# A hybrid decoder step on one core: tokens turned in two halves, gate products set among the layer norm's parts, residual rows loaded in six parts

## The chip, the cores and the metric

The kernel is one program on one core of a Trainium2 chip. A core has a matrix engine (PE, with its weight loads shown apart as PEld), a vector engine (DVE), a scalar engine (ACT), a general engine (POOL) and a queue engine for loads (SP); ACT and POOL can issue loads too. Engines run side by side and wait for each other by semaphores. The metric is device time in microseconds, of the slowest core, here the only one. Less is better.

## What is computed

One layer for 512 prompt tokens and 32 sample tokens (8 sequences of 4), width 2048, all in float32:

```
xn = rmsnorm(x) * g_mix
xr, yr, ca, cb, ga, gb = split(xn @ w_in)          # 1024 x4, 2048 x2 columns
xc = causal_dwconv(xr, width 4)
r, i = sigmoid(xc_heads @ w_r + b_r), sigmoid(xc_heads @ w_i + b_i)
h  = scan(a = exp(-8 softplus(-lam) r), b = sqrt(1 - a^2) (i * xc))
branch_a = (h * gelu(yr)) @ w_a
dc = causal_dwconv(ca * sigmoid(cb), width 31)
branch_b = silu(layernorm(dc) * ln_g + ln_b) @ w_b
merged = sigmoid(ga) * branch_a + sigmoid(gb) * branch_b
x  = x + merged @ w_out                             # the residual rows are x
x  = x + peer(rmsnorm(x) * g_ffn)                   # 8 heads, top 16 of 16384 experts: rows of u_tab, v_tab
y  = rmsnorm(x) * g_final                           # and the new states
```

## The kernel before

Tokens stand in five tiles `xt[:, t, :]` of 128 rows (tile 4 holds the 32 sample tokens). SP loads the sample tile, then tiles 0 to 3, then the first weights. ACT issues the 12 parameter loads into `rows` (76 rows of 1024), squares the five tiles one by one with a sum, and takes one root for all (`root`). DVE scales the five tiles. PE turns tokens to channels (`tokens_to_channels_all`): for each of 16 channel blocks five transposes into one of four PSUM buffers; ACT copies a rounded high part `xh` from it, DVE the difference `xl`. PE then turns the convolution states and the keys, and after `staged_read` the products begin.

The first stage of products (`product3`, eight turns of a loop) makes the four 1024-wide parts of `w_in` from `xh`, `xl` and two-part weights. DVE and ACT do convolutions, scan and gates beside it.

The gate stage works on group A (the last prompt tile and the samples, 160 columns) and later on group B (384 columns). Output columns come in pairs of 128. A pair is four products: gate a and gate b from whole tokens `xp` (`xh + xl`, 16 blocks deep, weights in four slots of 512 KB), branch a from `ha` (slots 0 and 1) and branch b from `silu` (slots 2 and 3). ACT takes a sigmoid of each gate (`a_gate`, `b_gate`), DVE multiplies and adds (`merge`). In front of branch b of a group stands its layer norm: PE sums (`norm_mean`), DVE centres, ACT squares, PE sums again (`norm_squares`), ACT takes the root (`norm_root`), DVE scales, ACT makes `silu`. For group A the order of the first three pairs is written out on PE, and the norm of group B is threaded into pairs 1 and 2; pairs 3 to 7 run in a loop in steady order. SP is one queue of waits and loads in program order: each slot is loaded again once the product that read it is done (`w_used`, `ga_done` and so on).

Once all of `xp` is made (`xp_ready`), POOL loads the residual rows `xa` of group A: 1 MB of prompt rows and four copies of the 256 KB of sample rows. Behind pair 7 come the output product, the residual, queries, scores, and then the expert rows, which fill the rest of the program.

Of the kernel before, what the change touches and what calls it, by code (L numbers as in the profile page):

```python
# [26 lines left out]
ALU = mybir.AluOpType  # L27
# [29 lines left out]
PAIR = ((0, 1), (2, 3))  # L57
NA, NBT = P + TS, 3 * P
COLS = (slice(NBT, T), slice(0, NBT))
WIDTH = (NA, NBT)  # L60
TILES = (slice(0, 2), slice(2, 5))
UNITS_A = HEADS + 2
# [124 lines left out]
def hybrid_step(nc, x_prompt, x_sample, state_rnn_conv, state_rnn_h, state_cm_conv, g_mix, w_in,  # L187
# [15 lines left out]
    with ExitStack() as ctx:  # L203
# [33 lines left out]
        junk = region(0, D)  # L237
# [4 lines left out]
        o_h = o_2 + 9216  # L242
        reg_h = region(o_h, 2 * CC * T + CC * E_N)
# [214 lines left out]
        def _(sp):  # L458
            sp.dma_start(xt[0:TS, NT - 1, :], xs_rows).then_inc(x_in[NT - 1], 16)
            for t in range(NT - 1):  # L460
                sp.dma_start(xt[:, t, :], x_prompt[0, t * P:(t + 1) * P, :]).then_inc(x_in[t], 16)
# [23 lines left out]
            sp.wait_ge(ca_done, CC + 1)  # L485
            sp.wait_ge(cb_done, CC + 1)
# [16 lines left out]

            def branch_weights(g, freed):
                branch_pieces(0, g, freed)
                with sp.Fori(1, PAIRS) as i:
                    row, used = i * 2 + (DC * g + 1), i * 8 + 8 * PAIRS * g
                    branch_pieces(i, g, ((w_used, used), (ba_done, row), (w_used, used + 1), (bb_done, row)))
# [29 lines left out]
            branch_weights(0, ((w_used, 1), (ba_done, 1), (w_used, 1), (bb_done, 1)))  # L538
# [46 lines left out]
        def _(pool):  # L585
# [118 lines left out]
        def _(act):  # L704
# [3 lines left out]
            for r, src in [(R_WR, w_rconv[0]), (R_BR, b_rconv), (R_BRG, b_r), (R_BIG, b_i), (R_LAM, lam),  # L708
                           (R_WC, w_cconv[0]), (R_BC, b_cconv), (R_LNG, ln_g), (R_LNB, ln_b),
                           (R_GM, g_mix.rearrange("l (a n) -> (l a) n", n=CH)),  # L710
                           (R_SRC, state_rnn_conv.rearrange("l b j n -> (l b j) n")), (R_SH, state_rnn_h[0])]:
                act.dma_start(rows[r:r + src.shape[0], :], src).then_inc(rows_in, 16)
# [7 lines left out]
            def root(n, tiles=slice(0, NT)):  # L720
                act.wait_ge(ssq_ready, (2 * NT if n > 1 else 0) + tiles.stop)
# [1208 lines left out]
```

## Time and profile before

| | us |
|---|---|
| median of 3 runs (3812.41 to 3819.88) | 3816.64 |
| profiled execution, its own time | 3814.8 |
| its span | 3813.0 |
| PE busy in the span | 3052.9 (80%) |
| DVE busy | 2567.2 (67%) |
| ACT busy | 677.0 (18%) |
| POOL busy | 1379.1 (36%) |
| first input product starts | 57.42 |
| last input product ends | 462.3 |
| merge of the third pair of group A starts | 584.9 |

Busy shares are means over stages that differ, so the table alone tells little: a change of one stage is read in that stage. In the rows below a timeline row gives start, duration, engine, line, operation, its operands and the number of instructions drawn together; a bracket is the idle time before it and what ended that. A product in float32 is recorded as two instructions. The granted clock is a share of 2.4 GHz.

### The profile page before, as it was taken

The page shows a single profiled execution, that of the slowest core. Times are in us where ns is not written, and L with a number is a line of the kernel's source. Part 1 is how long each engine was busy: PE and PEld are TensorE (multiplying, and loading weights), DVE is VectorE, ACT ScalarE, POOL GpSimd, SP SyncE. Part 2 cuts the span into 40 slices and gives each one's busy share as a digit, 9 for nine tenths or more (in the row PEclk, how much of TensorE's full clock was granted, in tenths as well). Part 3 has the DMA queues.
Part 4 walks back from the last instruction along what each step waited for, and adds up shares of the span by engine and source line. Part 5 has one row for each costly group of instructions (what it writes and reads, how often), then busy time and mean ns, then how long its engine had stood idle before and what let it go on. Part 6 is the DMA issues. An engine that isn't in the chain of part 4 may idle for free.

```text
span 3813.0 us, 34681 instructions
## 1 busy us (share of the span) xinstructions
PE 3052.9 (80%) x11870; PEld 1936.5 (51%) x11870; DVE 2567.2 (67%) x3500; ACT 677.0 (18%) x1424; POOL 1379.1 (36%) x876
## 2 busy tenths in 40 slices
PE   6999989988999997989245545555278899999993
PEld 6999979986555554555111212222153334444441
DVE  3788831035677776767888888888875656665657
ACT  4444321011000000111000002555440000000000
POOL 2000000003344333324356666666522234433344
PEclk9999999988999998999677767877589999999996
DMA  4222257769999998989789999999859999999998
GB/s 123 86 85 85 89 182 241 238 209 348 346 385 387 377 385 313 380 326 347 264 366 422 422 421 419 414 421 394 315 200 356 381 416 422 421 421 421 421 422 347
DMA packets 389493, 1240.86 MB, mean 325 GB/s; under 512 B 22545, under 2 KB 263185, under 8 KB 263855
## 3 DMA queue, kind: packets, MB, share of 16 engines
q0 software_dynamic: 120720, 876.60, 56.7%
q1 hardware_dynamic: 258944, 356.03, 26.8%
q10 hardware_dynamic: 9711, 6.81, 0.6%
q8 instruction: 56, 0.92, 0.1%
q14 instruction: 62, 0.51, 0.0%
HBM read 1230.29 MB, written 9.90 MB: 325 GB/s over the span
## 4 chain that ended last, share of the span: by engine, by line
DMA 39%; PE 24%; DVE 19%; issue 11%; POOL 5%; ACT 1%; DVEq 0%; ACTq 0%; POOLq 0%; SPq 0%
DMA region<-in_v_tab_dram,region 28%; PE ps L1665 11%; DMA region<-in_u_tab_dram,region 8%; POOL region L612 5%; DVE region L1493 5%; DVE region L1439 4%; PE ps L1648 3%; PE ps L1650 3%; PE ps L1649 3%; DVE region L1430 2%; DMA region<-in_w_q_dram 1%; DVE region L1376 1%; DVE region L1373 1%; PE ps L1843 1%; DVE region L1375 1%
## 5 line engine op out<-in xcount | busy, mean ns | idle before, releaser
L612 POOL DMA_INDIRECT region<-in_u_tab_dram,region x544 | 862.7, 1586 | 1452.3 <-DVE region L1430 577.5
L1665 PE MATMUL ps<-region,region 128*128 128x160 f32 (+1 forms) x5120 | 1210.8, 399 | 73.0 <-DMA region<-in_w_q_dram 17.4
L1665 PEld LDWEIGHTS ps<-region,region 128*128 128x128 f32 x5120 | 852.6, 194 | 423.1 <-issue 38.1
L1493 DVE SCALAR_TENSOR_TENSOR region<-region,region 128x2048 f32<-128x2048 f32 x384 | 871.6, 2288 | 130.7 <-DMA region<-in_u_tab_dram,region 129.9
L1895 PE MATMUL ps<-region,region 128*128 128x512 f32 x2048 | 892.9, 598 | 34.5 <-DMA region<-in_v_tab_dram 33.7
L1439 DVE SCALAR_TENSOR_TENSOR region<-region,region,region 128x2048 f32<-128x2048 f32 x224 | 526.7, 2351 | 533.6 <-DMA region<-in_v_tab_dram,region 524.1
L1843 PE MATMUL ps<-region,region 128*128 128x512 f32 x512 | 357.3, 863 | 400.9 <-DMA region<-in_v_tab_dram,region 381.8
L1895 PEld LDWEIGHTS ps<-region,region 128*128 128x128 f32 x2048 | 390.3, 191 | 536.4 <-issue 484.5
L612 POOL DMA_INDIRECT region<-in_v_tab_dram,region x288 | 478.1, 1660 | 418.8 <-DVE region L1439 342.0
L1843 PEld LDWEIGHTS ps<-region,region 128*128 128x128 f32 x512 | 138.3, 283 | 605.4 <-issue 579.4
L1430 DVE SCALAR_TENSOR_TENSOR region<-region,region 128x2048 f32<-128x2048 f32 x160 | 363.3, 2286 | 20.9 <-DMA region<-in_u_tab_dram,region 20.6
L1648 PE MATMUL ps<-region,region 128*128 128x272 f32 x1024 | 297.4, 290 | 0.0
L1650 PE MATMUL ps<-region,region 128*128 128x272 f32 x1024 | 296.4, 289 | 0.0
L1649 PE MATMUL ps<-region,region 128*128 128x272 f32 x1024 | 294.8, 288 | 0.0
L962 ACT ACTIVATE region<-region 128x16 f32<-128x16 f32 x34 | 7.4, 217 | 1252.0 <-DVE region L1493 972.7
L1649 PEld LDWEIGHTS ps<-region,region 128*128 128x128 f32 x1024 | 193.1, 189 | 0.0
L1648 PEld LDWEIGHTS ps<-region,region 128*128 128x128 f32 x1024 | 192.7, 188 | 0.0
L1650 PEld LDWEIGHTS ps<-region,region 128*128 128x128 f32 x1024 | 192.6, 188 | 0.0
L1256 DVE SCALAR_TENSOR_TENSOR region<-region,region,region 128x512 f32<-128x512 f32 (+1 forms) x232 | 156.8, 748 | 0.0
L1865 PE MATMUL ps<-region,region 128*128 128x128 f32 x512 | 83.7, 320 | 75.3 <-ACT region L1020 51.6
L630 POOL DMA_DIRECT2D region<-in_x_prompt_dram x1 | 0.6, 576 | 388.6 <-DVE region L1311 388.6
L1865 PEld LDWEIGHTS ps<-region,region 128*128 128x128 f32 x512 | 77.0, 229 | 93.4 <-issue 88.4
(240 smaller groups left out, 1754.4 us busy)
## 6 DMA issues: line engine op xcount, KB each, us to landing
region<-in_v_tab_dram SPq DMA_DIRECT2D x128, 1024.0 KB
region<-in_w_in_dram SPq DMA_DIRECT2D x192, 512.0 KB
region<-in_w_out_dram SPq DMA_DIRECT2D x64, 512.0 KB
region<-in_w_q_dram SPq DMA_DIRECT2D x64, 512.0 KB
region<-in_w_a_dram SPq DMA_DIRECT2D x32, 512.0 KB
region<-in_w_b_dram SPq DMA_DIRECT2D x32, 512.0 KB
region<-in_u_tab_dram,region POOLq DMA_INDIRECT x544, 11.4
region<-in_x_prompt_dram SPq DMA_DIRECT2D x7, 1024.0 KB, 14.9
```

The source lines that it names most:

```text
L612: pool.indirect_dma_start(out=slot, out_offset=None, in_=rows_ap, in_offset=bass.IndirectOffsetOnAxis(ap=idx[:, k:k + 1], axis=0)).then_in ...
L1256: mark(stt(out=run, in0=glupad[:, k:k + TP], scalar=tap(k), in1=run, op0=ALU.mult, op1=ALU.add))
L1430: stt(out=u_a[s], in0=u_a[s], scalar=1.0, in1=xn_tile(u), op0=ALU.mult, op1=ALU.mult, accum_out=dots[u % 2][:, p % TOPK:p % TOPK + 1]).the ...
L1439: stt(out=total, in0=v_a[s], scalar=w_all[:, e:e + 1], in1=total, op0=ALU.mult, op1=ALU.add).then_inc(v_added, 1)
L1493: stt(out=u_b[s], in0=u_b[s], scalar=1.0, in1=xn_tile(UNITS_A + u), op0=ALU.mult, op1=ALU.mult, accum_out=dots[u % 2][:, k:k + 1]).then_in ...
L1648: mm(halves[j][:, a, :], hi, xh[:, k, h], start=(k == 0), stop=False)
L1649: mm(halves[j][:, a, :], hi, xl[:, k, h], start=False, stop=False)
L1650: last = mm(halves[j][:, a, :], lo, xh[:, k, h], start=False, stop=(k == DC - 1))
L1665: last = mm(outs[n][:, 0:WIDTH[g]], wide[s][:, q, n * P:(n + 1) * P], rhs(k), start=(k == 0), stop=(k == n_k - 1))
L1843: last = mm(acc[0][:, b * 512:(b + 1) * 512], diag[:, m % ND, :], v_a[n % SLOTS_V][:, b * 512:(b + 1) * 512], start=first, stop=last_row)
L1865: last = mm(bank(4 + n % 4)[:, q * P:(q + 1) * P], one_b[n % 2][:, q, :], one_a[n % 2][:, q, :], start=True, stop=True)
L1895: last = mm(acc[n][:, b * 512:(b + 1) * 512], w, v_t[s][:, b * 512:(b + 1) * 512], start=(c == 0), stop=False)
```

## The change

At the start, SP loads tile 0, then seven one-row parameters, each written as 16 pieces of 64 numbers, then tiles 1 to 3 and the samples, and waits for tile 2 before the first weights. ACT issues the other six parameter loads, with the 31 rows of `w_cconv` split into 16 and 15. The Sqrt table is loaded ahead of the squares. Tokens are turned in two halves: tiles 0 and 1 (256 columns), then tiles 2, 3 and the samples (288 columns), with squares, root and scaling of the second half set among the copies of the first. State and key blocks wait for their own PSUM buffer only.

In the gate stage, whole tokens of group A are made in four quarters, the first ahead of the last chunk's unit, and gate a of pair 0 follows quarter by quarter. The first three pairs of group A have a new written order on PE, with loads to match on SP (`first_branches`), in which pairs 1 and 2 take slots 2, 3, 0, 1. POOL loads the residual rows in six parts, each behind a branch a of pairs 2 to 5.

```diff
@@ sync
+            sp.dma_start(xt[:, 0, :], x_prompt[0, 0:P, :]).then_inc(x_in[0], 16)
+            for r, src in [(R_BR, b_rconv), (R_BRG, b_r), (R_BIG, b_i), (R_LAM, lam), (R_BC, b_cconv),
+                           (R_LNG, ln_g), (R_LNB, ln_b)]:
+                sp.dma_start(rows[r:r + 1, :].rearrange("o (a n) -> o a n", a=16),
+                             src.rearrange("o (a n) -> o a n", a=16)).then_inc(rows_in, 16)
+            for t in range(1, NT - 1):
+                sp.dma_start(xt[:, t, :], x_prompt[0, t * P:(t + 1) * P, :]).then_inc(x_in[t], 16)
             sp.dma_start(xt[0:TS, NT - 1, :], xs_rows).then_inc(x_in[NT - 1], 16)
-            for t in range(NT - 1):
-                sp.dma_start(xt[:, t, :], x_prompt[0, t * P:(t + 1) * P, :]).then_inc(x_in[t], 16)
+            sp.wait_ge(x_in[2], 16)
...
-            sp.wait_ge(ca_done, CC + 1)
-            sp.wait_ge(cb_done, CC + 1)
...
+            def first_branches():
+                a, b, turn = 4 * CH, 4 * CH + D, (2, 3, 0, 1)
+                columns_at(w_in_v, a, PAIR[0] + PAIR[1], ((half_used[0], 2 * CC + 1), (ca_done, CC + 1),
+                                                          (half_used[1], 2 * CC + 1), (cb_done, CC + 1)))
+                columns_at(w_in_v, b, PAIR[0] + PAIR[1], ((w_used, 2), (w_used, 3), (w_used, 4), (ga_done, 3)))
+                columns_at(w_a_v, 0, PAIR[0], ((w_used, 5), (w_used, 6)))
+                columns_at(w_in_v, a + 2 * P, turn, ((w_used, 7), (gb_done, 3), (w_used, 8), (ba_done, 3)))
+                columns_at(w_in_v, b + 2 * P, turn, ((w_used, 9), (w_used, 10), (w_used, 11), (ga_done, 5)))
...
@@ gpsimd
-            pool.wait_ge(xp_ready, 5)
-            pool.dma_start(xa[:, 0, :], x_prompt[0, NBT:TP, :]).then_inc(x_again, 16)
+            pool.wait_ge(xp_ready, 8)
+            for n in range(2):
+                pool.wait_ge(ba_done, 2 * (n + 3) + 1)
+                half = slice(n * CH, (n + 1) * CH)
+                pool.dma_start(xa[:, 0, half], x_prompt[0, NBT:TP, half]).then_inc(x_again, 16)
             for g in range(4):
+                pool.wait_ge(ba_done, 2 * (g // 2 + 5) + 1)
                 pool.dma_start(xa[g * TS:(g + 1) * TS, 1, :], xs_rows).then_inc(x_again, 16)
@@ scalar
+            for r, src in [(R_WC, w_cconv[0, 0:16]), (R_WC + 16, w_cconv[0, 16:CW]),
+                           (R_SRC, state_rnn_conv.rearrange("l b j n -> (l b j) n")), (R_SH, state_rnn_h[0]),
+                           (R_WR, w_rconv[0]), (R_GM, g_mix.rearrange("l (a n) -> (l a) n", n=CH))]:
...
+            nc.scalar.activation(small[:, 66:67], ones[:, 0:1], ACT.Sqrt)
+            square(0, 0)
+            square(1, 1)
+            root(slice(0, 2))
...
+            square(2, 2)
+            for half in range(2):
+                for k in range(DC):
+                    act.wait_ge(xT_done, half * DC + k + 1)
+                    nc.scalar.activation(xh[:, k, FIRST[half]], ps[:, k % 4, 0:WIDE[half]], ACT.Copy,
+                                         scale=par[:, k % CC, R_GM + k // CC:R_GM + k // CC + 1]).then_inc(xT_act, 1)
+                    if half == 0 and k == 1:
+                        square(3, 3)
+                    if half == 0 and k == 5:
+                        square(4, NT - 1)
+                        root(slice(2, NT))
+                    if half == 1 and k == 3:
+                        high(PAIR[0], 0)
...
@@ vector
+            tokens_scaled(0)
+            tokens_scaled(1)
+            for half in range(2):
+                for k in range(DC):
...
+                    if half == 0 and k in (9, 11, 13):
+                        tokens_scaled({9: 2, 11: 3, 13: NT - 1}[k])
...
-            recurrence_and_unit(CC - 1)
-
-
+            recurrence(CC - 1)
             dve.wait_ge(cb_done, CC + 1)
-            tt(xp[:, :, COLS[0]], xh_f[:, :, COLS[0]], xl_f[:, :, COLS[0]], ALU.add).then_inc(xp_ready, 1)
+            first_tile_whole(0)
+            unit(CC - 1)
+            step.before(1)
+            for q in range(1, 4):
+                first_tile_whole(q)
@@ tensor
+            product_pair((bank(0), bank(1)), ALL, u, 0, xp_of(0), w_used,
+                         lambda k: (xp_ready, k // 4 + 1)).then_inc(ga_done, 2)
...
+            product_pair(banks(0), PAIR[1], u + 3, 0, xp_of(0), w_used, late=u + 2, pieces=4)
+            pe.wait_ge(dc_ready, CC)
+            norm_mean(0)
+            product_pair(banks(0), PAIR[0], u + 3, 0, xp_of(0), w_used, pieces=4, done=2).then_inc(ga_done, 2)
             pe.wait_ge(mean_read, 1)
             norm_squares(0)
+            product_pair(banks(1), turned_slots, u + 4, 0, xp_of(0), w_used, late=u + 3).then_inc(gb_done, 2)
             pe.wait_ge(sd_ready, 1)
+            product_pair(banks(3), PAIR[1], u + 4, 0, silu_of(0), w_used, lambda k: (silu_ready, k + 1)).then_inc(bb_done, 2)
+            branch_a(0, 1)
             pe.wait_ge(merged_ready, 4)
             norm_mean(1)
```

PE, before, from the transposes of the extracts on. `region_53` to `region_56` are weight slots 0 to 3, `region_58` is `xp`, the first `region_61` is `ex` or `dc`, then `ha`, `region_67` is `silu`:

```order
L1752 MATMUL ps<-region_121,region_61 98x128 x8
L1733 MATMUL ps<-region_61,region_121 128x160 x8
L1665 MATMUL ps<-region_61,region_53 128x160 x8
L1665 MATMUL ps<-region_61,region_54 128x160 x8
L1740 MATMUL ps<-region_59,region_121 128x160 x8
L1665 MATMUL ps<-region_67,region_55 128x160 x8
L1665 MATMUL ps<-region_67,region_56 128x160 x8
L1665 MATMUL ps<-region_58,region_53 128x160 x8
```

Mean, branch a, squares and branch b of pair 0 follow each other, with no gate product between them. PE, after, from branch a of pair 0 on (`xp` is `region_57` here; mean is L1800, squares L1807):

```order
L1732 MATMUL ps<-region_61,region_53 128x160 x8
L1732 MATMUL ps<-region_61,region_54 128x160 x8
L1732 MATMUL ps<-region_57,region_55 128x160 x8
L1732 MATMUL ps<-region_57,region_56 128x160 x8
L1800 MATMUL ps<-region_61,region_121 128x160 x8
L1732 MATMUL ps<-region_57,region_53 128x160 x8
L1732 MATMUL ps<-region_57,region_54 128x160 x8
L1807 MATMUL ps<-region_58,region_121 128x160 x8
L1732 MATMUL ps<-region_57,region_55 128x160 x8
L1732 MATMUL ps<-region_57,region_56 128x160 x8
```

Half of pair 1's gate a now stands ahead of the mean, its other half between mean and squares, and its gate b behind the squares; the extracts' transposes have moved up between gate a and gate b of pair 0.

SP, before, at the program's start:

```order
L459 DMA region_60<-in_x_sample_dram 32x2048
L461 DMA region_60<-in_x_prompt_dram 128x2048 x4
L477 UNCONDITIONAL_BRANCH
L477 ISA
L468 ISA
L468 DMA region_53<-in_w_in_dram 128x8x128
```

SP, after, at the same place:

```order
L461 DMA region_59<-in_x_prompt_dram 128x2048
L464 DMA region_58<-in_b_rconv_dram 1x1024
L464 DMA region_58<-in_b_r_dram 1x1024
L464 DMA region_58<-in_b_i_dram 1x1024
L464 DMA region_58<-in_lam_dram 1x1024
L464 DMA region_58<-in_b_cconv_dram 1x1024
L464 DMA region_58<-in_ln_g_dram 1x1024
L464 DMA region_58<-in_ln_b_dram 1x1024
L467 DMA region_59<-in_x_prompt_dram 128x2048 x3
L468 DMA region_59<-in_x_sample_dram 32x2048
```

Seven parameter rows stand between tile 0 and tile 1, and the sample tile is last.

## Rows read from the trace of the kernel before

**Rows 1.** Windows: busy of PE, PEld, DVE, ACT, POOL (instructions); clock, DMA share, GB/s

```profile
0.00:57.40 57.40, 28.21 (x120) 21.66 (x121) 18.59 (x23) 29.70 (x38) 10.56 (x26) 1.00 0.53 158
57.40:462.30 404.90, 404.90 (x3139) 397.06 (x3137) 307.53 (x508) 169.80 (x207) 24.85 (x12) 1.00 0.28 80
462.30:506.70 44.40, 31.39 (x201) 30.15 (x201) 38.29 (x61) 8.65 (x19) 1.98 (x4) 0.90 0.55 169
506.70:529.80 23.10, 18.82 (x97) 18.56 (x98) 2.63 (x11) 4.04 (x9) 0.59 (x2) 0.75 0.77 250
584.90:733.00 148.10, 148.10 (x1094) 148.10 (x1093) 10.45 (x36) 7.15 (x26) 0.00 (x0) 1.00 0.79 242
```

**Rows 2.** Timeline of all engines, 0 to 60 us

```profile
1.22 1.94 SPq L461 DMA_DIRECT2D region<-in_x_prompt_dram  x4
...
18.79 1.91 ACT L729 ACTIVATE region<-region 128x2048 f32<-128x2048 f32 x1 [1.96 <-DMA region<-in_x_prompt_dram]
...
20.80 1.28 ACT L722 ACT_TABLE_LOAD   x1
...
22.66 6.06 DVE L1144 TENSOR_SCALAR region<-region,region 128x2048 f32<-128x2048 f32 x5
...
23.44 1.25 PE L1586 MATMUL ps<-region,region 76*128 76x76 f32 x8 [23.44 <-DMA region<-in_state_rnn_h_dram]
...
28.77 1.12 PE L1597 MATMUL ps<-region,region 128*128 128x128 f32 x4 [4.08 <-DVE region L1144]
...
30.06 1.12 PE L1597 MATMUL ps<-region,region 128*128 128x128 f32 x4
...
34.85 2.51 ACT L743 ACTIVATE region<-ps,region 128x544 fp32r<-128x544 f32 x4
...
35.57 2.86 DVE L1149 SCALAR_TENSOR_TENSOR region<-ps,region,region 128x544 fp32r<-128x544 f32 x4 [2.59 <-ACT region L743]
...
51.10 3.44 PE L1627 MATMUL ps<-region,region 120*128 120x120 f32 x16 [1.67 <-ACT region L743]
...
57.42 0.37 PE L1648 MATMUL ps<-region,region 128*128 128x272 f32 x1
```

**Rows 3.** Loads of the prompt tiles, from issue to landing

```profile
DMA to landing us min/median/max: 5.7/10.5/16.1
```

**Rows 4.** DMA queues, 0 to 60 us: ACT's queue; packets, bytes, share

```profile
q10 hardware_dynamic: 110, 0.31, 1.5%
```

**Rows 5.** Timeline of PE, 462 to 735 us

```profile
467.25 19.11 PE L1665 MATMUL ps<-region,region 128*128 128x160 f32 x128 [4.89 <-DVE region L1281]
...
490.48 1.69 PE L1752 MATMUL ps<-region,region 128*98 128x128 f32 x8 [4.12 <-DVE region L1264]
...
499.56 0.71 PE L1740 MATMUL ps<-region,region 128*128 128x160 f32 x4
...
502.54 0.81 PE L1740 MATMUL ps<-region,region 128*128 128x160 f32 x4 [0.22 <-ACT region L827]
...
506.70 11.14 PE L1665 MATMUL ps<-region,region 128*128 128x160 f32 x64 [3.36 <-ACT region L837]
...
522.12 7.62 PE L1665 MATMUL ps<-region,region 128*128 128x160 f32 x32 [4.27 <-DMA region<-in_w_in_dram]
...
529.58 5.32 PE L1733 MATMUL ps<-region,region 128*128 128x384 f32 x16
...
561.20 6.21 PE L1740 MATMUL ps<-region,region 128*128 128x384 f32 x16
...
567.24 165.34 PE L1665 MATMUL ps<-region,region 128*128 128x160 f32 x1216
```

**Rows 6.** Timeline of DVE, gate stage

```profile
464.38 2.82 DVE L1281 TENSOR_TENSOR region<-region,region 128x2560 f32<-128x2560 f32 x1
...
584.90 0.33 DVE L1305 TENSOR_TENSOR region<-ps,region 128x160 f32<-128x160 f32 x1 [4.02 <-PE ps L1665]
```

More of the change, by code:

```diff
@@ L718, in high, with square @@
                     nc.scalar.activation(whi[s], wraw[s], ACT.Copy).then_inc(hi_ready[s], 1)
-            def root(n, tiles=slice(0, NT)):
-                act.wait_ge(ssq_ready, (2 * NT if n > 1 else 0) + tiles.stop)
-                nc.scalar.activation(rstd[:, tiles], ssq[:, tiles], ACT.Sqrt, bias=eps, scale=1.0 / D).then_inc(rms_sqrt, 1)
-            act.wait_ge(const_ready, 1)
-            for n, t in enumerate((NT - 1, 0, 1, 2, 3)):
+            def square(n, t):
                 rows_t = slice(0, TS if t == NT - 1 else P)
@@ L730, in _, with root @@
                                      accum_out=ssq[rows_t, t:t + 1]).then_inc(ssq_ready, 1)
-            root(1)
+            def root(tiles):
+                act.wait_ge(ssq_ready, tiles.stop)
+                nc.scalar.activation(rstd[:, tiles], ssq[:, tiles], ACT.Sqrt, bias=eps, scale=1.0 / D).then_inc(rms_sqrt, 1)
+            act.wait_ge(const_ready, 1)
+            nc.scalar.activation(small[:, 66:67], ones[:, 0:1], ACT.Sqrt)
+            square(0, 0)
+            square(1, 1)
+            root(slice(0, 2))
             act.wait_ge(stagedT, 1)
@@ L812, in a_gate @@
                 act.wait_ge(merged_ready, row + 1)
-                nc.scalar.activation(sg[row % 2][0][:, 0:n], bank(4 * (row % 2))[:, 0:n], ACT.Sigmoid).then_inc(sga_ready, 1)
+                nc.scalar.activation(sg[row % 2][0][:, 0:n], bank(row if row < 2 else 4 * (row % 2))[:, 0:n], ACT.Sigmoid).then_inc(sga_ready, 1)
             def b_gate(g, m):
@@ L1558, in _ @@
                     dve.wait_ge(gfin_in, 16)
-                    normalised(slice(0, 2), 4, 0)
+                    normalised(slice(0, 2), 5, 0)
                 if r == ROWS_1 + V_LAG:
@@ L1653, in product3, with product_pair @@
                 return last
-            def product_pair(outs, s0, pieces, use, g, rhs, used, ready=None):
-                n_k = 4 * pieces
-                for s in range(s0, s0 + pieces):
-                    pe.wait_ge(w_landed[s], use * 16 + 16)
+            def product_pair(outs, slots, use, g, rhs, used, ready=None, late=None, pieces=None, done=0):
+                n_k = 4 * (pieces or len(slots))
+                for m, s in enumerate(slots):
+                    pe.wait_ge(w_landed[s], (use if late is None or s in PAIR[0] else late) * 16 + 16)
                     for q in range(4):
-                        k = (s - s0) * 4 + q
+                        k = (done + m) * 4 + q
                         if ready is not None:
```

156 lines of the change are left out of this document (86 added, 70 removed).

## The prediction

> **What bounds the kernel now.** I read the windows by stage first, then the timeline of the matrix engine (PE) where it waits: a bracket behind a row is the idle time before it and what ended it. The windows [rows 1] show PE busy for 28.2 of the first 57.4 us, in which tokens are loaded, normalised and turned, and all the time from 57.4 to 462.3 (404.9 of 404.9 us): input products, which the change does not reorder. From 462.3 two stretches, of 44.4 and 23.1 us, have PE busy only 31.4 and 18.8 us, at granted clocks of 0.90 and 0.75 (1 is 2.4 GHz; these are means of 2.4 and 1.2). From 584.9 on PE is full again (148.1 of 148.1 us). Everything after is fed by this chain: routing needs the gated product, the table rows need routing, and no load in that later part starts at a fixed time. So what the first 57 us and the stretch from 462 to 585 lose or gain should arrive at the end unchanged. The change touches just these two.
>
> **Start, before.** The reader is to follow one line [rows 2]: the last token tile's square starts at 18.79, after a wait of 1.96 for its load; after square, a table load of 1.28 and root the vector engine scales five tiles from 22.66 in 6.06 (1.21 each); PE turns channels from 28.77, one per (30.06 - 28.77) = 1.29 us; 16 state and 16 key blocks follow from 51.10, and the first product starts at 57.42. The two last steps take 57.42 - 51.10 = 6.3 us.
>
> **Start, after.** Only tiles 0 and 1 have to be squared before the first half is turned. The Sqrt table is loaded ahead and leaves the line. Where tile 1 lands decides. Loads from issue to landing take 5.7 for tile 0 (issued at 1.22: lands 6.9) and at most 16.1 (tile 3, issued near 2.6: 18.7) [rows 3], so a 1 MB tile costs (18.7 - 6.9) / 3 = 3.9 us. With no sample tile ahead of it tile 0 lands near 6. Tile 1 has seven row loads ahead of it in the same queue. An issue took 1.94 / 4 = 0.49 [rows 2], so it is issued by 1.2 + 7 x 0.49 = 4.6, and 5.7 later, the least a tile took, is 10.3; behind tile 0 alone it would be 6 + 3.9 = 9.9. I take 10.5; the ends are 8.1 (there when its square can start) and 9.9 + 3.4 = 13.3 (both in full). Square 2.1 (1.91 and its read-out), root 0.3, reciprocal 0.2, two scalings 2.4: PE starts to turn at 15.5 instead of 28.8.
>
> That is not the gain, because the second half waits for the rest: the scalar engine has to fit parameter copies 0.7, three squares (3 x 2.1) and a root between its copies, and the vector engine three scalings (3.6) between its differences. One copy of 544 columns took 2.51 / 4 = 0.63 [rows 2]; a difference 2.86 / 4 = 0.72; for 256 columns I estimate 0.35 and 0.41. Line: root of two tiles done 12.9; copies, 13.6; tile 2, there 3.9 behind tile 1, at 14.4: 16.5; two pieces, 17.2; tile 3, by the same step at 18.3, somewhat before with fewer rows beside it, say 17.5: 19.6; four pieces 21.0; sample tile 23.1; root 23.4. Then four differences 1.7, reciprocal 0.2, three scalings 3.6 with four differences between them 1.7, hand-overs 0.5: the second half starts at 31.1. It has three blocks per channel instead of five: 1.29 less two blocks of 1.12 / 4 = 0.28 is 0.73, say 0.77, x 16 = 12.3, end 43.4. Its state and key blocks no longer wait for the last difference; + 6.3 = 49.7. Gain 57.4 - 49.7 = 7.7. Bounds: 10 if tile 1 is there at 8.1, 5 if it comes at 13.3.
>
> The parameter rows are a condition of the first half: the scalar engine's copies need them, and their last load was waited for until 23.4 [rows 2]. The "16 pieces" are not in the program: SP's order shows each row as 1x1024, one run. What has changed is the 31-row load, now 16 and 15 rows, and seven rows that left the scalar queue. Twelve loads by 23.4 is 1.95 a load; the six left are there by 11.7, and turned (1.25 [rows 2]) by 12.95, just when the root is done. The ends are 6, behind tile 0, and 23.4.
>
> That queue carried 110 packets for 76 rows [rows 4], so 34 were not rows. The Trainium skill, page "DMA: Bandwidth & Descriptors", section "Why a DMA increments its semaphore by 16 and not by 1", says that a load runs on the largest number of DMA engines up to 16 that divides its outer dimension, and that each of them posts one count: 31 rows on one engine, 16 on 16, an unsplit row on one. By that rule the counts are 4 + 7 x 1 + 1 + 2 + 12 + 8 = 34, and the trace agrees. By it, too, the seven single rows now stand ahead of tile 1 on one engine, which pushes tile 1 toward 13.3 and the sum toward 3790; by the landings alone it is the sum below.
>
> **Gate stage.** In the full stretch 1216 records take 165.34 us [rows 5]: 0.136 each, so a gate product (64 records) 8.70 and a branch product (32) 4.35. Up to the end of the third pair PE has six of each, 52.2 + 26.1; transposes of the extracts 1.7; means 16 x 0.136 = 2.2 and 5.3; squares, paced by the scalar engine, 3.8 (499.56 to 503.35) and 6.2 [rows 5]. Sum 97.5. It took from 462.3 to 584.9 (where the merge of that pair starts [rows 6]) 122.6. The 25.1 between are waits of 4.9, 4.3, 4.1 and 3.4 [rows 5], together 16.7, and 8.4 of the same work done slower: 19.11 for two gates instead of 17.4; 11.14 for 64 records instead of 8.7; 7.62 for 32 instead of 4.35 [rows 5], with granted clocks down to 0.75 in that stretch [rows 1].
>
> After, the order is followed wait by wait. The 4.9 was for one addition of all 16 channels (2.82 [rows 6]); now PE starts behind a quarter of it: 0.85. The weights of slots 0 to 2 are asked for before the last input product ends, since SP no longer waits for that end. The 4.1 was for the long convolution, which ends just before the transposes at 490.48. PE now has gate a, transposes, gate b, branch a and half a gate in front: 463.2 + 8.7 + 1.7 + 8.7 + 4.35 + 4.35 = 491.0, so nothing is left. Behind the mean comes the other half gate, behind the squares gate b of pair 1 (8.7), which covers root, scaling and silu, for whose first piece PE waited 3.4. One new wait: branch a of pair 1 needs the merge of pair 0, which needs branch b just before it: three additions of 0.33, 1.0. Queued behind it on PE is all of pair 1. The 4.3 for weights goes, since each slot is freed at least three quarters of a gate before it is read, as in the full stretch, where that lead suffices. So 97.5 + 0.85 + 1.0 = 99.3, 23.3 less than 122.6. I charge 1 for work that goes slower after the small waits: 8.4 over 16.7 us of waits is 0.5 per us waited (ends 0 and 3).
>
> **Residual rows.** 2 MB were issued in one go once whole tokens were done, and were in flight ahead of the weights for which PE waited 4.3 [rows 5]. Now six loads come behind branch a of pairs 2 to 5, in the full stretch with its DMA share of 0.79 [rows 1]. What hides them is the lead of three quarters of a gate. Nothing: 0; at the old price, 4.3 + 3.3 for 2 MB, 7.6. I take 0.5, as four bursts of a quarter each.
>
> **Sum.** 7.7 + 23.3 - 1 - 0.5 = 29.5 off the profiled execution's own 3814.8 (its span is 3813.0): 3785.3. The median of the three runs, 3816.64, is 1.8 above that execution, so on their scale 3787.
>
> **Rivals.**
> - The rows land late. If packets of seven single rows and six loads still queue on one engine until 23.4, the scalar engine's copies start behind their turning at 24.7 and not at 12.9; less 1.1 of waits for tiles that are then gone, the product starts at 60.4. The start loses 3, the gate stage keeps 21.8: 3816.6 - 18.8 = 3798. For it: 1x1024 in the order. Against: the 31-row line is broken.
> - The new order runs ahead of its weights. SP is one queue of waits in program order, and the slots of pair 1 are taken in turned order. Three waits of 4.3 are 13: 3787 + 13 = 3800. Against: no piece has less lead than in the full stretch.
> - The gain is given back, because a later stage waits for something that does not move: 3816. For it: later DMA waits fill most of the chain. Against: each of those loads waits for routing.
> - Slower: the residual loads. Place: the full stretch, where PE has no idle time. Price: each of the six makes PE miss a weight piece, 4.3 of wait and 3.3 of slow product, 6 x 7.6 = 45.6 against a gain of 30.0: 3816.6 + 15.6 = 3832. It decides once a load holds a piece up by more than its lead of 6.5 us less its own flight. Against: before, 7.6 was the price of all 2 MB at once.
>
> **How the numbers follow.** Forecast 0.72, rows late 0.10, weights late 0.10, given back 0.04, slower 0.04. Measurements of this kernel cannot tell 0.2% (7.6 us) from no change. The first three are faster by more: 0.92; given back is the same, 0.04; the last 0.04. The forecast's own bounds (start 5 to 10, clock 0 to 3, residual 0 to 7.6, all seldom together) give 3780 to 3797 or so; with some us for the spread of the runs, 3812 to 3820, and with the two rivals near 3799 at its upper end, 8 in 10 is 3777 to 3801.
>
> **What would show it.** Right: first product near 50; PE from the last input product to the merge of the third pair near 99 us, with no wait over 1.5; extracts' transposes before gate b; no wait in the 148 us after. Wrong: transposes of the parameter rows after 13; PE waits on weight loads in pair 1, or behind 557 where residual halves are issued; an end that moved by less than the first product and the third pair did together.

## The result: 12.5 us less, where 29.5 were forecast

The changed kernel takes 3804.14 us (median of 8 runs, 3801.36 to 3808.24) against 3816.65 for the kernel before (8 runs): a ratio of 0.9969, 95% interval 0.9959 to 0.9979, so 8 to 16 us less. A later set of times gave 3806.15 against 3814.75, ratio 0.9977 (0.9965 to 0.9990). The forecast was 3787, with a range of 3777 to 3801. The sign was right; the time lies outside the range, and the gain is under half of what was forecast.

The profiled execution of the changed kernel has a span of 3804.9 us and took 3806.7 itself. Its windows by stage, with the columns of [rows 1]:

```profile
0.00:49.57 49.57, 27.53 (x120) 18.52 (x121) 21.07 (x40) 30.92 (x55) 10.56 (x26) 1.00 0.62 183
49.57:454.50 404.93, 404.93 (x3139) 397.04 (x3137) 307.64 (x508) 170.18 (x208) 24.86 (x12) 1.00 0.29 84
454.50:500.00 45.50, 43.85 (x319) 43.14 (x319) 39.79 (x68) 11.40 (x25) 0.00 (x0) 1.00 0.66 203
500.00:515.00 15.00, 10.90 (x63) 10.69 (x62) 1.44 (x5) 2.18 (x5) 0.00 (x0) 0.78 0.63 206
515.00:558.80 43.80, 43.72 (x273) 38.18 (x272) 12.70 (x25) 13.78 (x24) 0.57 (x1) 1.00 0.58 177
558.80:714.20 155.40, 149.67 (x1088) 148.94 (x1087) 10.36 (x35) 7.61 (x26) 2.78 (x6) 0.99 0.81 241
```

The reader is to see three things. The start is 57.42 - 49.57 = 7.85 us shorter, and the input products take 404.93 us as before. The gate stage is dense except from 500 to 515, where PE is busy 10.9 of 15 us at a granted clock of 0.78. And the stretch behind it, which in the kernel before had PE busy for 148.1 of 148.1 us, now has 5.7 us of idle time.

The start, from the timeline of all engines (start, duration, engine and line; the bracket is the idle time before and what ended it), answers to [rows 2]:

```profile
10.65 1.25 PE L1649 MATMUL ps<-region,region 76*128 76x76 f32 x8 [10.65 <-DMA region<-in_g_mix_dram]
11.45 1.91 ACT L758 ACTIVATE region<-region 128x2048 f32<-128x2048 f32 x1 [3.11 <-DMA region<-in_x_prompt_dram]
...
14.02 2.48 DVE L1187 TENSOR_SCALAR region<-region,region 128x2048 f32<-128x2048 f32 x2
...
16.56 2.89 PE L1661 MATMUL ps<-region,region 128*128 128x128 f32 x12 [4.66 <-DVE region L1187]
...
31.23 0.69 PE L1661 MATMUL ps<-region,region 128*128 128x128 f32 x2 [2.44 <-DVE region L1187]
...
45.05 3.02 PE L1692 MATMUL ps<-region,region 120*128 120x120 f32 x16
...
49.57 0.37 PE L1715 MATMUL ps<-region,region 128*128 128x272 f32 x1
```

Parameter rows are turned at 10.65, tile 1 is squared at 11.45, PE starts to turn at 16.56, the second half at 31.23, and the first product stands at 49.57. The forecast said 12.95, 10.5, 15.5, 31.1 and 49.7.

The gate stage and what follows, PE's timeline (answers to [rows 5]):

```profile
455.51 8.93 PE L1732 MATMUL ps<-region,region 128*128 128x160 f32 x64 [1.01 <-DVE region L1325]
464.28 1.04 PE L1817 MATMUL ps<-region,region 128*98 128x128 f32 x8
...
509.99 7.09 PE L1732 MATMUL ps<-region,region 128*128 128x160 f32 x32 [4.10 <-DMA region<-in_w_a_dram]
...
587.41 26.35 PE L1732 MATMUL ps<-region,region 128*128 128x160 f32 x192 [0.44 <-DMA region<-in_w_in_dram]
615.72 26.35 PE L1732 MATMUL ps<-region,region 128*128 128x160 f32 x192 [1.96 <-DMA region<-in_w_in_dram]
645.40 69.01 PE L1732 MATMUL ps<-region,region 128*128 128x160 f32 x496 [3.33 <-DMA region<-in_w_in_dram]
```

The waits for the whole-token sum, the long convolution and the silu [rows 5] are gone or cut to 1.01. In their place stand waits for weights: 4.10 before branch a of pair 1, whose 32 products then take 7.09 instead of 4.35, and three in pairs 4 to 6. The other requests in flight there are the residual loads. POOL's timeline:

```profile
554.94 0.57 POOL L664 DMA_DIRECT2D region<-in_x_prompt_dram  x1 [446.60 <-PE ps L1732]
580.75 0.55 POOL L664 DMA_DIRECT2D region<-in_x_prompt_dram  x1 [25.24 <-PE ps L1732]
607.53 1.01 POOL L667 DMA_DIRECT2D region<-in_x_sample_dram  x2 [26.23 <-PE ps L1732]
635.84 0.97 POOL L667 DMA_DIRECT2D region<-in_x_sample_dram  x2 [27.30 <-PE ps L1732]
```

Each of the three waits ends 6.7 to 9.6 us behind one of the last three of these issues.

Where the gain stands along the program is read from the start of the same DVE instruction in both traces:

| instruction | before | after | earlier by |
|---|---|---|---|
| (PE) first input product | 57.4 | 49.6 | 7.9 |
| merge of the third pair ([rows 6], 558.82 after) | 584.9 | 558.8 | 26.1 |
| first add of a residual row | 732.9 | 714.7 | 18.2 |
| first dot row of the experts | 851.9 | 834.9 | 17.0 |
| last dot row | 1893.7 | 1885.3 | 8.5 |
| end | 3813.0 | 3804.9 | 8.1 |

So in these two executions 26.1 us were won by 559, 8 went while the residual rows arrived, and 10 more behind that, where the instructions are the same in both kernels. (The medians differ by 12.5 at the end, these two traces by 8.1.)

### The profile page after: what moved, and what is told of

Read it like the earlier page. It is cut to its first block, busy times and chain, and to the rows that moved or that the text cites. A ratio compares the mean times of both kernels' runs of the same rounds, so it can differ in the third digit from the quotient of the medians.

```text
span 3804.9 us, 34655 instructions
## 1 busy us (share of the span) xinstructions
PE 3044.7 (80%) x11870; PEld 1927.3 (51%) x11870; DVE 2569.7 (68%) x3520; ACT 678.5 (18%) x1441; POOL 1375.0 (36%) x877
## 4 chain that ended last, share of the span: by engine, by line
DMA 39%; PE 24%; DVE 19%; issue 11%; POOL 5%; ACT 1%; DVEq 0%; ACTq 0%; SPq 0%; POOLq 0%
DMA region<-in_v_tab_dram,region 29%; PE ps L1732 10%; DMA region<-in_u_tab_dram,region 8%; DVE region L1556 6%; POOL region L643 5%; DVE region L1502 4%; PE ps L1715 3%; PE ps L1717 3%; PE ps L1716 3%; DVE region L1493 2%; DMA region<-in_w_in_dram 1%; DMA region<-in_w_q_dram 1%; DVE region L1439 1%; DVE region L1436 1%; DVE region L1438 1%
## 5 line engine op out<-in xcount | busy, mean ns | idle before, releaser
L1493 DVE SCALAR_TENSOR_TENSOR region<-region,region 128x2048 f32<-128x2048 f32 x160 | 363.2, 2286 | 19.2 <-DMA region<-in_u_tab_dram,region 19.0
## 6 DMA issues: line engine op xcount, KB each, us to landing
region<-in_u_tab_dram,region POOLq DMA_INDIRECT x544, 11.5
region<-in_x_prompt_dram SPq DMA_DIRECT2D x7, 1024.0 KB, 13.8
```

The costliest lines, as they stand in the source:

```text
L1493: stt(out=u_a[s], in0=u_a[s], scalar=1.0, in1=xn_tile(u), op0=ALU.mult, op1=ALU.mult, accum_out=dots[u % 2][:, p % TOPK:p % TOPK + 1]).the ...
```

## The experiments

Two theories are tested first. **Transfers:** the weights are late in pairs 4 to 6 because of the residual loads, and in pair 1 because of ACT's output copies. Its rival: the weights are late by their own order. **Carry:** what the first residual add has won reaches the end. Its rival: a part is given back beside the expert rows.

### The parts apart, and a pure delay

start_only is the kernel before with the new start alone; gates_only has the new gate order and residual loads alone, with the start of before. Each is the diff of the change, cut to one part.

> The kernel before with the new start alone: tokens turned in two halves, the parameter rows' new order on SP and ACT. The gate stage and the residual loads are those of before. All theories: first input product near 49.6 us instead of 57.4, so 7.8 us early, and the merge of the third pair about 7.8 early (577), since the gate stage is untouched. What tells them apart is the end. Carried in full: the time falls by 7.8, to about 3809. Part is given back beside the expert rows: the time falls by about two thirds of it, 5, to about 3811.5. Residual theory (new residual loads cost 8 us in pairs 4 to 6): the first add of a residual row is still 7.8 early here, as the loads are the old ones.

> The kernel before with the new gate order and the residual rows in six parts; the start is that of before. First product unchanged at 57.4. Merge of the third pair 18.3 us early (566.6), with the wait of 4 us for w_a of the first pair still there. Residual theory: 8 us are lost in pairs 4 to 6, so the first add of a residual row is only 10.4 early. Rival (the weights' order after the third pair is what is late in the changed kernel, because its start brought them closer): it is 16 to 18 early. End, carried in full: what the first add has, 10.4 (3806); given back by a third: 7 (3809.5).

no_residual replaces the six loads:

```diff
-            for n in range(2):
-                pool.wait_ge(ba_done, 2 * (n + 3) + 1)
...
-                pool.dma_start(xa[g * TS:(g + 1) * TS, 1, :], xs_rows).then_inc(x_again, 16)
+            nc.gpsimd.memset(xa, 0.0).then_inc(x_again, 1)
```

It leaves out the residual of the last prompt tile and of the samples, so its outputs are not the layer's, and behind the first add it looks up other experts. Up to the first add its work is that of the changed kernel.

> The changed kernel without the six residual loads: one memset of POOL puts zeros there, so 2 MB of transfers are left out of pairs 3 to 6 (the rows of the last tile and the samples lack their residual, and other experts are looked up). Merge of the third pair as in the changed kernel, 558.8. Residual theory: PE waits for no w_in in pairs 4 to 6 (5.7 us in the changed kernel), and the first add of a residual row moves from 714.7 to about 707 (26 early). Rival (weights late by their own order): 714 again. End: residual theory with a carry of 1:1 gives 8 us less than the changed kernel, 3796; with a third given back about 5 less, 3799; rival 3804.

late_start puts a delay ahead of everything:

```diff
+            for _ in range(40):
+                step.link(nc.gpsimd.memset(aa, 0.0))
             nc.gpsimd.memset(glupad[:, 0:CW - 1], 0.0).then_inc(const_ready, 1)
```

> The changed kernel with 40 more memsets of POOL ahead of the constants that ACT and PE wait for, a pure delay of some 22 us (the first product tells how much, d). Nothing else is changed. Carried in full: the end is later by d too, about 3826. A gate beside the expert rows gives back part of what comes early (and so swallows part of what comes late): the end is later by about two thirds of d, 14 to 15 us, 3819; matching instructions of the expert stage would lie d later at 860 us and two thirds of d later at 1430.

Measured, as differences from the first trace of the kernel before (first two columns of numbers) and from its median in the same set of runs (3815.38, 24 runs):

| kernel | third pair merged | first residual add | median time, ratio and interval |
|---|---|---|---|
| start_only | -7.1 | -7.1 | -3.6, 0.9995 (0.9986 to 1.0004) |
| gates_only | -18.7 | -11.5 | -7.6, 0.9985 (0.9976 to 0.9994) |
| no_residual | -25.5 | -25.5 | -19.2, 0.9944 (0.9931 to 0.9958) |
| late_start | -5.0 | +5.5 | +8.4, 1.0027 (1.0016 to 1.0038) |

Up to the first residual add the parts add up: 7.1 + 11.5 = 18.6, the changed kernel has 18.2. Without the residual loads nothing at all is lost between the third pair and the first add, and PE's only wait for weights from 456 on is the one in pair 1:

```profile
PE ps L1725 <- DMA region<-in_w_a_dram: 4.3, 1, 4.3
```

(engine, what it waited for, us in total, times, longest; no_residual, 456 to 708). So the residual loads are what costs 7.9 between the third pair and the first add, and the weights' own order costs nothing there. The carry is not decided by these: every median is 3 to 6 us worse than the first add says, late_start too, which is later and not earlier.

### The two transfers moved

copy_early issues one transfer earlier:

```diff
+            act.dma_start(cc_s[0, :, 0:CW - 1 - NS, :], state_cm_conv[0, :, NS:CW - 1, :]).then_inc(out_a, 16)
             for n in range(2):
                 act.wait_ge(stagedT, 2 + n)
...
             act.wait_ge(exT_read, 1)
-            act.dma_start(cc_s[0, :, 0:CW - 1 - NS, :], state_cm_conv[0, :, NS:CW - 1, :]).then_inc(out_a, 16)
```

> The changed kernel with one transfer moved: the 832 KB copy of the old convolution rows from DRAM to DRAM (16 packets of 52 KB), which ACT issues at 497 us, is issued some 450 us earlier, among the input products, where DMA is busy 0.29 of the time. Theory: this copy held up the first w_a (landed after 10.0 us instead of 4.8), so the wait of 4.1 us at 510 goes, the 32 products behind it take their 4.35 us instead of 7.09, and the third pair is merged at about 552 instead of 558.8. Rival: w_a is late because its slots come free late; then the wait stays at 4 and the merge at 558. The residual loads still cost 8 us, first add of a residual row at about 708. End: 5 to 7 us less than the changed kernel, 3798; rival 3804.

The wait for weights is gone. PE's timeline of copy_early, and the transfers of the changed kernel and of copy_early around that place (KB of one, median us from issue to landing):

```profile
509.07 4.62 PE L1732 MATMUL ps<-region,region 128*128 128x160 f32 x32 [1.08 <-DVE region L1365]
```

```profile
region<-in_w_a_dram SPq DMA_DIRECT2D x2, 512.0 KB, 10.0
out_dram<-in_state_cm_conv_dram ACTq DMA_DIRECT2D x1, 832.0 KB
```

```profile
region<-in_w_a_dram SPq DMA_DIRECT2D x2, 512.0 KB, 5.4
```

While the copy was under way the queue of the weights (q1) moved little. Packets, MB and share of the changed kernel from 500 to 505, then of copy_early from 502 to 507, as it runs 2.1 later:

```profile
q1 hardware_dynamic: 359, 0.35, 25.9%
```

```profile
q1 hardware_dynamic: 1129, 1.12, 69.9%
```

What is left is the wait of 1.08 for the merge of pair 0, the 1.0 that the prediction had put there, and the 32 products take 4.62. From first product to the merge of the third pair copy_early needs 3.4 + 2.1 = 5.5 us less than the changed kernel (its own first product came 2.1 later). Its time: -20.7 against its set's 3817.60, ratio 0.9945 (0.9929 to 0.9961); its first residual add stands at 714.7 all the same, not earlier than in the changed kernel, since the residual loads cost it 11.3 instead of 7.9.

residual_spread cuts the same 2 MB into 16 loads, one behind each product of pairs 3 to 6:

```diff
-            for n in range(2):
-                pool.wait_ge(ba_done, 2 * (n + 3) + 1)
...
+            for n in range(16):
+                pool.wait_ge((ga_done, gb_done, ba_done, bb_done)[n % 4], 2 * (n // 4 + 3) + 3)
+                if n < 8:
+                    part_n = slice(n * 2 * P, (n + 1) * 2 * P)
+                    pool.dma_start(xa[:, 0, part_n], x_prompt[0, NBT:TP, part_n]).then_inc(x_again, 16)
+                else:
+                    q, part_n = slice((n - 8) // 2 * TS, ((n - 8) // 2 + 1) * TS), slice(n % 2 * CH, (n % 2 + 1) * CH)
+                    pool.dma_start(xa[q, 1, part_n], xs_rows[:, part_n]).then_inc(x_again, 16)
```

> The changed kernel with the same 2 MB of residual rows in 16 loads of 128 KB instead of two of 512 and four of 256, one behind each gate and branch product of pairs 3 to 6. Theory that the bursts delay single weight pieces past their slack: no wait for w_in in pairs 4 to 6, the first add of a residual row near 707 (as without the loads, 707.4) and the end 5 to 8 below the changed kernel, 3797 to 3799. Rival, volume: 2 MB more in a stage in which DMA is busy 0.8 of the time cost 8 us however they are cut; first add at 714, end at 3804. Third: sample rows land in 32 partitions only and are slow by themselves, so half of the loss stays: 711, 3801.

PE's timeline has one row from the third pair to the output stage, with no idle time in it:

```profile
550.23 157.01 PE L1733 MATMUL ps<-region,region 128*128 128x160 f32 x1152
```

The first add is 25.3 early, within 0.2 of no_residual. So it is the bursts and not the volume. (The size of a load and the moment of its issue were changed together.) Time -17.6, ratio 0.9953 (0.9936 to 0.9969). samples_spread cuts only the sample loads (the same eight as above, behind the products of pairs 5 and 6) and leaves the halves:

> The changed kernel with the halves of the last prompt tile as they are (two loads of 512 KB) and the four sample loads of 256 KB, each into 32 partitions, cut into eight of 128 KB, one behind each product of pairs 5 and 6. If it is the sample rows that hold up the weights: PE waits for w_in at most 0.5 us, first add 25 earlier than in the kernel before, as in residual_spread. If it is the two halves: 3 us or more of wait stay and the first add is 20 early.

Its waits, 456 to 720:

```profile
PE ps L1733 <- DMA region<-in_w_a_dram: 5.1, 1, 5.1
PE ps L1733 <- DMA region<-in_w_in_dram: 1.2, 2, 1.0
```

This lies between the two outcomes that were expected. The halves cost 1.8 (24.4 early at the third pair, 22.6 at the add), so some 6 of the 7.9 would be the sample loads; each figure is from one trace, and the same six loads cost 3 to 11 us from trace to trace. The sample loads are the smaller ones and land later. Landing times in the changed kernel, 550 to 690:

```profile
region<-in_x_prompt_dram POOLq DMA_DIRECT2D x2, 512.0 KB, 6.0
region<-in_x_sample_dram POOLq DMA_DIRECT2D x4, 256.0 KB, 6.9
```

There the sample loads are issued two at a time. In residual_spread, where every load is 128 KB and issued alone, they land later too:

```profile
region<-in_x_prompt_dram POOLq DMA_DIRECT2D x8, 128.0 KB, 4.2
region<-in_x_sample_dram POOLq DMA_DIRECT2D x8, 128.0 KB, 5.1
```

A load of prompt rows goes to 128 partitions, a sample load to 32. The Trainium skill, page "SBUF — State Buffer", section "Door 1: The DMA port swizzle", says that bits 2 to 4 and bit 6 of a partition's number pick one of 16 ports, so that 32 partitions, and 64 in a row too, reach only eight. The trace agrees so far: the same 128 KB took 5.1 us into 32 partitions and 4.2 into 128. That the ports are the reason no run here shows, as none spread the samples over other partitions, and a row of a sample load is also four times as long.

Both moves together, and both again later:

> The two edits of copy_early and residual_spread together in the changed kernel. If both theories hold, PE waits for no weights from 456 to the output stage, third pair merged at about 552, first add of a residual row near 700 (33 us earlier than the kernel before), and the time falls to about 3791 with all of it carried, to about 3794 if a sixth is given back. If volume is what counts: 708 and 3798.

> The two moves together once more (the 832 KB copy among the input products, residual rows in 16 loads of 128 KB), for a second trace and a narrower interval. First add near 702, 31 early; theory A: a gain anywhere from 23 to 32 in the median; theory B: 23 to 26, ratio near 0.9935.

3794.36 and 3788.82 us, ratios 0.9942 (0.9926 to 0.9959) and 0.9941 (0.9922 to 0.9959): under the kernel before by more than their intervals, and the second 17 us under the changed kernel in the same set. PE waits for no weights from 456 to 702, as the second trace's waits show, whole:

```profile
PE ps L1733 <- DVE region L1366: 1.1, 1, 1.1
PE ps L1733 <- DVE region L1326: 1.0, 1, 1.0
PE ps L1808 <- ACT region L874: 0.6, 3, 0.2
```

### What happens behind the first add

later_start is late_start with 160 memsets.

> The changed kernel with 160 memsets of POOL ahead of the constants (40 in late_start, which moved the first product by 20.6 us): the first product about 107 us later, near 157. It tells whether the last 3,000 us take up a part of any shift. Carried in full: the end 107 later than the changed kernel, near 3911, within the scatter of 3. A sixth taken up (late_start: 23.7 later at the first add, 19.6 at the median end; no_residual: 7.3 earlier there, 7.9 at the end, 25.5 against 19.2 from before): the end about 90 later, 3894.

First product 143.9, first add 809.4, 94.7 later than in the changed kernel; time 3900.82 (ratio 1.0222, 1.0208 to 1.0235), 96.7 later, or 95.7 with each kernel against the kernel before in its own set. Nothing of a large shift is taken up, so the rival of a proportional give-back falls. (The delay came out as 94 us and not as the 107 that was expected.) Then both kernels were traced again.

> The kernel before, unchanged, for a second trace of it. First product at 57 within 1, first add of a residual row at 732.9 within 1. Theory A (the last 3,080 us scatter from one execution to the next by some 5 us, whatever came before): from the first dot row to the last somewhere between 1,038 and 1,051 us (1,041.8 in the first trace; nine other traces 1,038.2 to 1,050.4), and from the last dot row to the end between 1,913 and 1,926. Theory B (the kernel before has a shorter last part by its own): 1,041.8 and 1,919.3 within 1.

> The changed kernel, unchanged, for a second trace and more times. First product at 50.6 within 1 (five other kernels with this start had it at 50.2 to 51.7, the first trace at 49.6), first add of a residual row near 715.5. Theory A: dot rows between 1,038 and 1,051 us and a time between 3801 and 3808, so a gain of 8 to 17. Theory B (3 to 8 us of what the first add gains are lost behind it, whatever the execution): a gain of 10 to 14.

The stretch from first to last dot row, and from there to the end, as windows of before, before_again, after, after_again (columns of [rows 1]):

```profile
851.90:1893.70 1041.80, 913.11 (x3046) 558.39 (x3044) 742.48 (x1022) 96.38 (x204) 383.90 (x253) 0.94 0.93 351
1893.70:3812.00 1918.30, 1345.22 (x3102) 610.91 (x3102) 1405.51 (x1742) 325.79 (x823) 954.04 (x576) 0.85 0.95 390
```

```profile
852.60:1893.60 1041.00, 913.16 (x3047) 557.08 (x3045) 742.47 (x1023) 96.40 (x205) 384.94 (x253) 0.94 0.93 351
```

```profile
834.90:1885.30 1050.40, 913.49 (x3046) 559.54 (x3045) 742.55 (x1023) 96.25 (x205) 379.15 (x253) 0.94 0.92 348
1885.30:3804.00 1918.70, 1340.57 (x3102) 607.00 (x3102) 1405.27 (x1742) 325.83 (x823) 954.13 (x576) 0.85 0.95 390
```

```profile
832.50:1882.90 1050.40, 916.47 (x3047) 561.70 (x3045) 742.52 (x1023) 96.43 (x205) 381.31 (x253) 0.94 0.92 348
```

The work is the same (PE 913, DVE 742.5), the clock too; 9 us more are idle time, and both traces of each kernel agree; the last 1,918 us are alike. That looked like a property of the program, or of the moment at which the stage begins. Four more kernels were run for it: late_start again, and 60, 90 and 120 memsets.

> late_start once more: the changed kernel with 40 memsets of POOL ahead of the constants. First add of a residual row at 738 within 2. Moment theory (the length of the dot-row stage is set by when it begins): from the first dot row to the last 1,038.2 us as before, within 1.5. Scatter theory: anywhere from 1,038 to 1,051. Program theory (the changed program takes 1,050 by itself, and the 1,038.2 was a stray): 1,050.

> The changed kernel with 60 memsets of POOL ahead of the constants: first product near 82, first add near 749. Moment theory: a length of the dot-row stage between 1,038 and 1,050 that need not be either end. Program theory: 1,050 within 1.

> The changed kernel with 90 memsets of POOL ahead of the constants: first product near 101, first add near 767. Moment theory: a length of the dot-row stage between 1,038 and 1,050, other than that of late_60 by more than 2. Program theory: 1,050 within 1.

> The changed kernel with 120 memsets of POOL ahead of the constants: first product near 119, first add near 785. Moment theory: a length of the dot-row stage between 1,038 and 1,050, with the four delays spread over at least 5 us. Program theory: 1,050 within 1 in all of them.

Dot-row stage: 1038.2 in late_start, 1045.4 in late_again, 1044.0, 1051.2 and 1041.6 in the other three. late_start and its repeat:

```profile
856.70:1894.90 1038.20, 914.38 (x3046) 560.50 (x3044) 742.50 (x1023) 96.50 (x204) 385.10 (x253) 0.94 0.93 352
```

```profile
860.90:1906.30 1045.40, 913.61 (x3046) 556.37 (x3044) 742.54 (x1023) 96.33 (x204) 389.37 (x253) 0.95 0.93 350
```

The program theory falls: the changed program with a delay takes anything from 1038 to 1051. The theory of the moment is not supported: the same kernel, first add at 738.4 and 738.1, differs by 7.2. It is not quite ruled out, as the first dot rows of the two were 4.2 apart. Scatter is what is shown. Over 17 traces of kernels with the residual rows in place, the time from the first add to the end runs from 3074.7 to 3093.3.

What stays open: the medians. Ten timed comparisons of a kernel that loads the residual rows can be set against its first add (the kernel before has it at 732.2, the mean of its two traces). In nine of them the median time has 2 to 10 us more behind the first add than the kernel before (copy_early 3 less; median of the ten 4.7), in kernels that start the stage earlier and in those that start it later. Why its last part should be the shorter one, no run here has shown; it does not depend on how much a kernel gained.

## Why the prediction was wrong, step by step

**Start, 7.7: held, in part by luck.** 7.85 in the first trace, 7.8 in the second; seven other kernels with this start had it at 50.0 to 51.7, so 5.7 to 7.4 less than 57.4. The parameter rows were turned at 10.65, so the rival "rows late" fell. Tile 1 was squared at 11.45, 0.95 later than assumed and short of 13.3. This did not reach the second half, 0.13 late, since tile 2 was squared without a wait at 14.44, where the forecast had it land. Then two misses cancelled: the second half took 45.05 - 31.23 = 13.8 us to turn instead of 12.3, and the two last steps 49.57 - 45.05 = 4.5 instead of 6.3. Of the 16 shares of tile 1, 15 had landed by 10.4 and the last at 11.4. One late share is what the rule would give that the prediction took from the Trainium skill, page "DMA: Bandwidth & Descriptors", section "Why a DMA increments its semaphore by 16 and not by 1" (an unsplit row runs on one engine); the trace agrees with it in kind, at 1 us and not 3. That the seven rows are the reason is not shown: in the kernel before, with these rows in ACT's queue, the last share of tile 3 came 2.7 us behind the other 15, and no run spread the rows over more engines.

**Gate stage, 23.3 less 1 for the clock: 18.2 measured.** The waits that were to go went, and the 0.85 and 1.0 that were to come came (1.01; 1.08 where nothing covers it). The step that failed is "the 4.3 for weights goes, since each slot is freed at least three quarters of a gate before it is read". The lead was there: the first piece was asked for at 499.44 and PE was ready at 505.9. But it landed only at 509.85, as another transfer was in the way. In the kernel before, two sets of transfers were in flight ahead of that wait, and the prediction named only one. Queues of the kernel before, 500 to 530 us (packets, MB, share of 16 engines):

```profile
q1 hardware_dynamic: 3451, 3.43, 35.2%
q0 software_dynamic: 336, 2.10, 25.4%
q10 hardware_dynamic: 193, 1.25, 10.6%
```

q0 are the residual rows, q10 ACT's outputs, issued behind `norm_silu(0)` and moved with it to 497 by the change. (How the old 4.3 divides between the two was not tried.) Their share is small, but 832 KB of them are 16 packets of 53,248 bytes, which took 2.06 to 3.26 us each in the changed kernel, between 499.7 and 505.5. So branch a of pair 1 cost 4.10 of wait and 7.09 - 4.35 = 2.7 of slow product, 6.8 in place of the 1.0 of wait and 1.0 of slow product that were charged. The slow product is the clock's: windows of the changed kernel, the wait and then the 32 products in two parts, and the 32 products of copy_early (columns of [rows 1]):

```profile
505.90:509.99 4.09, 0.00 (x1) 0.03 (x1) 1.44 (x5) 2.18 (x5) 0.00 (x0) 0.79 1.00 341
509.99:513.00 3.01, 3.01 (x11) 3.01 (x12) 0.00 (x0) 0.00 (x0) 0.00 (x0) 0.50 0.37 129
513.00:517.08 4.08, 4.08 (x23) 4.08 (x23) 0.00 (x0) 0.00 (x0) 0.00 (x0) 0.74 0.27 71
```

```profile
509.07:513.69 4.62, 4.62 (x33) 4.62 (x34) 0.51 (x2) 1.97 (x5) 0.00 (x0) 1.00 0.62 180
```

While PE stood still for 4.10 us the granted clock fell from 1.00 to 0.50 (1.2 GHz), at which 11 records took 3.01 us, 0.27 each instead of 0.136, and it rose again within the product; behind the wait of 1.08 in copy_early it stayed at 1.00. So the price of 0.5 per us waited is a mean over unlike waits. Every DMA that a moved step issues belongs in the sum; these were overlooked.

**Residual rows, 0.5: mis-sized, 7.9.** It is the term with the largest miss, and at the edge of its bounds of 0 to 7.6 (7.9 in the first trace, 6.4 in the second). "What hides them is the lead of three quarters of a gate" failed: a lead that suffices for weights alone (148.1 of 148.1 us) does not hide loads of 256 or 512 KB beside them, though it hides 128 KB at a time (residual_spread). Its price, 4.3 + 3.3 for 2 MB, came from a stretch in which PE was idle for other reasons as well. The rival "slower" had the right mechanism and a price six times too high: 5.7 of wait and about 2 of slower work for all loads, not 7.6 for each.

**Weights late, the rival at 3800:** near in its time, but not for its reason. no_residual and copy_early, each where its transfers are gone, and both_moved throughout show that the weights' order is in time.

**The carry, 1:1: right in size for a large shift, not shown for this one.** later_start carries 94.7 as 96.7. The gain of 18 at the first add came out as 12.5 and 8.6. The prediction put nothing in for a stage of 3,080 us that scatters by 19 from trace to trace, and what it named as a sign, an end that moves by less than the first product and the third pair, cannot be read from two traces of such a stage.

**In sum:** 7.85 + 18.2 - 7.9 = 18.2 at the first add, where 29.5 were forecast; 11 of the 17 us that are missing at the end are two sets of transfers, both cured by moving them, and about 6 are not explained.

## What to carry to other kernels

Where PE runs without a gap on streamed weights, price every other transfer in that stretch by what it does to one weight piece: how long little else gets through (here some 5 us for 832 KB), not only its mean share of the bandwidth. Put copies that depend on nothing into a stage with idle DMA, and cut the rest to a size that one piece's lead can take, one behind each product. When code is moved, list the transfers that it issues, on each queue. And compare a gain inside the program at several instructions before its end is read: a long stage behind it can scatter by more than the change is worth.

## What the runs showed of the hardware beyond that

Two MB beside a full stream of weights cost 0.4 us at most in 16 loads (157.01 us without a gap, 156.64 without the loads) and 3 to 11 us in six (ten traces of kernels with those six loads, by what the first add loses on the third pair). Beside a copy from DRAM to DRAM of 832 KB two weight loads of 512 KB took 10.0 us to land, and 5.4 with the copy moved away (copy_early). The Trainium skill, page "DMA: Bandwidth & Descriptors", section "Queues, rings and completion order", says that each DMA engine takes turns between queues by whole packets and finishes one before it switches; the trace agrees so far, with packets of the copy of up to 3.26 us, half as long as the 6.5 us lead of a weight piece, and 0.35 MB of weights moved from 500 to 505 where copy_early moved 1.12; which engine carried which packet it does not tell. After a wait of 4.10 us the next 32 products took 7.09 instead of 4.35 us, at a mean granted clock of 0.50 (1.2 GHz) over the first 3.0 us and 0.74 over the rest, and after one of 1.08 they took 4.62 at 1.00.
